# Loading an expert's first matrix in two transfers of 4 MB with runs of 32 KB instead of four of 2 MB with runs of 16 KB

## The chip, the cores and the metric

The kernel runs on one core of a Trainium2 chip. The metric is the device time of one execution in microseconds (us), the median of several runs of the whole program.

## The reference

One decoder layer on 256 tokens of width 1024, all in float32: RMSNorm, a token mixer of three kinds of heads, a residual, then RMSNorm, a mixture of 32 experts with the four best per token, a residual, and a last RMSNorm. The change lies in the experts. Cut to what matters:

```python
logits = xt @ w_router + b_router
top_val, top_idx = lax.top_k(logits, 4)
gate = jax.nn.softmax(top_val, axis=-1)
# for each expert e, on the tokens that chose it:
hh = xb @ w1[e] + b1[e]                       # w1[e]: 1024 x 2048, 8 MB
glu = jnp.minimum(hh[:, 0::2], 7.0)
lin = jnp.clip(hh[:, 1::2], -7.0, 7.0)
act = glu * jax.nn.sigmoid(1.702 * glu) * (lin + 1.0)
y   = act @ w2[e] + b2[e]                     # w2[e]: 1024 x 1024, 4 MB
# y times its gate is added to the token's row
```

Every expert's weights are read once, 12 MB each, some 400 MB in all.

## The kernel before, in words

The mixer takes the first 158 us or so. Then come n items, one per expert (32 here, numbered 0 to 31; more only if an expert got over 64 tokens). An item gathers its tokens, multiplies them by w1 ("up", lines L1553 to L1578), applies the activation, multiplies by w2 ("down", L1580 to L1595), and combines the result into `h`.

**Buffers.** `w1_ring` holds eight chunks of 1 MB, that is one whole w1. A chunk is the 128 rows of w1 that one accumulation step over the partitions takes; up runs over chunks 0 to 7, eight matmul records each (four matmuls, each recorded twice). `w2_ring` holds two w2 of 4 MB.

**Transfers.** All weights are issued by SP (SyncE), in program order, in one queue. `load_w1` (L377 to L383) issues four transfers of 2 MB, each for a pair of chunks, and waits ahead of each until TensorE has used that pair in the item before (`w1_used`, raised once per chunk). `load_w2` (L385 to L391) issues two of 2 MB, each after the down two items back is through with that half. In the program, items 4 to 17 are loaded in the order w1(i), w2(i+1), and from item 18 (`AHEAD = 18`) in the order w1(i), w2(i); at the switch w1(18) and w1(19) go out ahead of w2(19). The last item has its w1 in pairs and its w2 in quarters.

**Which rows a chunk has.** The view `w1_pair` deals the rows of w1 so that a partition holds rows that follow one another: with `j=2`, partition p has in pair a the rows 256a + 2p and 256a + 2p + 1, one run of 16 KB in HBM, and a pair's transfer reads one stretch of 2 MB. The tokens' columns must be dealt alike: `scaled_rows` on ScalarE (L715 to L719) writes the normalised tokens in that order, once; `row_gain` holds the norm's gain in that order.

**Order on TensorE** (`item`, `up`, `after_up`): bias matmuls, wait for `xe_ready`, up with a wait for `w1_in[k // 2]` ahead of chunks 0, 2, 4 and 6, then the gather of the next item, combine of the item before, transposes, down, and the next item's bias and up. The activation on VectorE waits for the item's whole up.

Of the kernel before, what the change touches and what calls it, by code (L numbers as in the profile page):

```python
# [71 lines left out]
def build(nc, x, norm_mix, w_in, b_fox_f, fox_gain, hgrn_lb, hgrn_gain, pool_w, pool_scale, w_out,  # L72
          norm_moe, w_router, b_router, w1, b1, w2, b2, norm_final, out):
    with ExitStack() as ctx:
# [155 lines left out]
        first_gain, moe_gain, ss_rest = cols(KC), cols(KC), cols(1)  # L230
        row_gain = cols(KC).rearrange("p (a j) -> p a j", j=2)

# [9 lines left out]
        wout_in = [sem(f"wout_in{n}") for n in range(4)]  # L242
        w1_in = [sem(f"w1_in{a}") for a in range(KC // 2)]
        first_in = [sem(f"first_in{k}") for k in range(KC)]
        early_in = [sem(f"early_in{k}") for k in range(EARLY + 1)]
# [57 lines left out]

        w1_v = w1[0].rearrange("e (a p j) n -> e p a j n", p=P, j=2)
        w1_pair = w1[0].rearrange("e (a p j) n -> e p a (j n)", p=P, j=2)
        w2_half = w2[0].rearrange("e (g p j) n -> e p g (j n)", p=P, j=4)
# [12 lines left out]
        def _(sp):  # L319
# [16 lines left out]
            sp.dma_start(row_gain, norm_moe[0].rearrange("(a p j) -> p a j", p=P, j=2)  # L336
                          ).then_inc(late_in, 16)
# [7 lines left out]
            for k in range(KC):  # L345
                if k == KC - 1:
                    sp.wait_ge(score_mm, FOX_H)
                    sp.wait_ge(score_max, FOX_H)
                    sp.wait_ge(lvl_taken, NL + 1)
                    sp.dma_start(w1_extra, w1_pair[1, :, 0, :]).then_inc(early_in[0], 16)  # L350
                sp.wait_ge(proj_done, 4 + k)
                sp.dma_start(w1_ring[:, k, :], w1_v[0, :, k // 2, k % 2, :]).then_inc(first_in[k], 16)
            sp.dma_start(w1_early[2], w1_v[1, :, 1, 0, :]).then_inc(early_in[2], 16)

# [22 lines left out]
            def load_w1(i):  # L377

                e = i % E
                for a in range(KC // 2):  # L380
                    sp.wait_ge(w1_used, KC * (i - 1) + 2 * a + 2)
                    sp.dma_start(w1_slots(a), w1_pair[bass.ds(e, 1), :, a, :].rearrange("e p n -> (e p) n")
                                 ).then_inc(w1_in[a], 16)  # L383

            def load_w2(i, b):  # L385
# [8 lines left out]
            def load_chunk(i, k, signal):  # L394

                sp.dma_start(w1_ring[:, k, :], w1_v[i, :, k // 2, k % 2, :]).then_inc(signal, 16)

            def load_pair(i, a):

                sp.dma_start(w1_slots(a), w1_pair[i, :, a, :]).then_inc(w1_in[a], 16)  # L400

# [17 lines left out]
            sp.wait_ge(w1_used, KC + 7)  # L419
            sp.dma_start(w1_extra, w1_pair[3, :, 0, :]).then_inc(early_in[0], 16)  # L420
            for g in range(2):
# [13 lines left out]
            with sp.Fori(2, AHEAD // 2) as j:  # L435
# [157 lines left out]
        def _(act):  # L593
# [223 lines left out]
        def _(dve):  # L817
# [338 lines left out]
            def gained(k, n, bank):  # L1156

                pairs = (n + 1) // 2
                gain = row_gain[:, k // 2:k // 2 + pairs, :].rearrange("p a j -> p (a j)")
                return dve.tensor_tensor(xe[:, k:k + n, :], psum[:, bank, k * SLOTS:(k + n) * SLOTS].rearrange(  # L1160
                    "p (k s) -> p k s", s=SLOTS), gain.unsqueeze(2).to_broadcast([P, n, SLOTS]), ALU.mult)

            def gathered(i):

                dve.wait_ge(gatherT_mm, i)
                gain = row_gain.rearrange("p a j -> p (a j)").rearrange("p (g q) -> p g q", g=2)
                dve.tensor_tensor(xe.rearrange("p (g q) s -> p g q s", g=2),
# [105 lines left out]
        def _(pe):  # L1273
# [297 lines left out]

            def up(i, b):
# [43 lines left out]

            def item(i, b, loaded, bias=False):

                up(i, b)
                after_up(i, b, loaded, bias)  # L1620
# [69 lines left out]
            after_up(3, 1, 32)  # L1690
            with pe.Fori(2, pairs - 2) as j:
                i = j * 2
# [7 lines left out]
            for k in range(KC - 2):  # L1700
                if k % 2 == 0:
                    pe.wait_ge(w1_in[k // 2], 16 * n - 48 if k == 0 else 16 * n - 16)
                up_chunk(k, w1_ring[:, k, :], False)
            pe.wait_ge(w1_in[3], 16 * n - 16)
            for q in range(2):
# [44 lines left out]
```

## Time and profile before

| | |
|---|---|
| median of 3 runs | 1083.89 us (1083.41 to 1085.5) |
| profiled execution, its own time | 1084.35 us |
| its span, first to last instruction | 1082.6 us |
| TensorE (PE) busy | 1006.1 us, 93% |
| bytes read from HBM | 420.61 MB, 389 GB/s over the span |
| VectorE, ScalarE, GpSimd busy | 28%, 13%, 4% |

A busy PE in the profile is not PE at its peak. The share of the DMA engines is a mean over the core's 16 engines; it can show slightly over 1 where two packets of an engine overlap. A record of a DMA issue tells how long after it the last byte's landing was signalled; that includes the time it stood behind earlier transfers. PEclk is the granted clock of TensorE in tenths, where 9 is 0.9 or more.

### The profile page before, as it was taken

The page shows a single profiled execution, that of the slowest core. Times are in us where ns is not written, and L with a number is a line of the kernel's source. Part 1 is how long each engine was busy: PE and PEld are TensorE (multiplying, and loading weights), DVE is VectorE, ACT ScalarE, POOL GpSimd, SP SyncE. Part 2 cuts the span into 40 slices and gives each one's busy share as a digit, 9 for nine tenths or more (in the row PEclk, how much of TensorE's full clock was granted, in tenths as well). Part 3 has the DMA queues.
Part 4 walks back from the last instruction along what each step waited for, and adds up shares of the span by engine and source line. Part 5 has one row for each costly group of instructions (what it writes and reads, how often), then busy time and mean ns, then how long its engine had stood idle before and what let it go on. Part 6 is the DMA issues. An engine that isn't in the chain of part 4 may idle for free.

```text
span 1082.6 us, 12396 instructions
## 1 busy us (share of the span) xinstructions
PE 1006.1 (93%) x4877; PEld 418.4 (39%) x4877; DVE 306.5 (28%) x613; ACT 145.0 (13%) x277; POOL 40.4 (4%) x102
## 2 busy tenths in 40 slices
PE   7999999999999999999999999999999999999996
PEld 6888653333333333332333333333333333323331
DVE  2774433222222222211122222222222222111223
ACT  3332130111111101100011111111111011000112
POOL 6040100000000000000000000000000000000000
PEclk9999999999999999999999999999999999999999
DMA  9942668999999999999999999999999999999994
GB/s 297 344 162 82 244 272 339 423 407 429 428 427 430 427 429 428 430 427 429 429 430 427 429 429 430 427 428 429 429 428 427 430 427 429 428 429 427 428 424 189
DMA packets 49354, 422.40 MB, mean 390 GB/s; under 512 B 10258, under 2 KB 21906, under 8 KB 23730
## 3 DMA queue, kind: packets, MB, share of 16 engines
q1 hardware_dynamic: 47554, 421.47, 93.9%
q10 hardware_dynamic: 1776, 0.60, 0.2%
q8 instruction: 17, 0.28, 0.1%
q14 instruction: 7, 0.06, 0.0%
HBM read 420.61 MB, written 1.05 MB: 389 GB/s over the span
## 4 chain that ended last, share of the span: by engine, by line
DMA 52%; PE 46%; DVE 1%; issue 1%; ACT 0%; POOL 0%; SPq 0%; DVEq 0%; POOLq 0%
DMA w_ring<-in_w_dram 52%; PE psum L1562 20%; PE psum L1314 7%; PE psum L1583 7%; PE psum L1441 3%; PE psum L1605 2%; PE psum L1529 1%; PE psum L1337 1%; PE psum L1278 1%; PE psum L1544 1%; PE psum L1359 1%; PE psum L1537 0%; PE psum L1520 0%; PE psum L1556 0%; PE psum L1708 0%
## 5 line engine op out<-in xcount | busy, mean ns | idle before, releaser
L1562 PE MATMUL psum<-w_ring,arena 128*64 128x512 f32 x1992 | 446.5, 595 | 54.0 <-DMA w_ring<-in_w_dram 52.9
L1562 PEld LDWEIGHTS psum<-w_ring,arena 128*64 128x64 f32 x1992 | 138.1, 136 | 343.6 <-issue 228.5
L1583 PE MATMUL psum<-w_ring,arena 128*64 128x512 f32 x1024 | 226.8, 595 | 2.5 <-ACT arena L754 0.5
L1134 DVE TENSOR_SCALAR arena<-psum 128x512 f32<-128x512 f32 x31 | 21.5, 692 | 642.8 <-PE psum L1562 642.8
L1583 PEld LDWEIGHTS psum<-w_ring,arena 128*64 128x64 f32 x1024 | 71.6, 137 | 137.1 <-issue 131.6
L763 ACT ACTIVATE arena<-arena 128x512 f32<-128x512 f32 x31 | 19.5, 630 | 512.0 <-DVE arena L1134 512.0
L1151 DVE TENSOR_TENSOR h<-h,psum 128x1024 f32<-128x1024 f32 x62 | 72.3, 1208 | 3.3 <-PE psum L1605 3.3
L1605 PE MATMUL psum<-arena 64*128 64x512 f32 x248 | 61.6, 615 | 0.0
L1529 PE MATMUL psum<-xn,arena 128*64 128x512 f32 x248 | 58.5, 592 | 0.0
L1314 PE MATMUL psum<-arena,w_ring 128*128 128x256 f32 x224 | 50.7, 382 | 0.0
L767 ACT ACTIVATE arena<-psum 128x512 f32<-128x512 f32 x32 | 19.1, 597 | 216.8 <-PE psum L1583 216.8
L1314 PEld LDWEIGHTS psum<-arena,w_ring 128*128 128x128 f32 x224 | 41.9, 190 | 6.5 <-issue 0.4
L1605 PEld LDWEIGHTS psum<-arena 64*128 64x128 f32 x248 | 21.3, 186 | 39.7 <-issue 39.7
L587 POOL TENSOR_TENSOR small<-small 128x1 f32<-128x1 f32 x2 | 0.4, 193 | 920.6 <-ACT arena L807 920.5
L1144 DVE TENSOR_TENSOR arena<-arena 128x512 f32<-128x512 f32 x31 | 32.7, 1056 | 1.1
L1529 PEld LDWEIGHTS psum<-xn,arena 128*64 128x64 f32 x248 | 17.9, 137 | 35.3 <-issue 35.3
L1314 PE MATMUL psum<-w_ring,arena 128*128 128x256 f32 x128 | 29.4, 382 | 0.0
L1441 PE MATMUL psum<-w_ring,arena 128*128 128x512 f32 x64 | 28.3, 594 | 0.0
L754 ACT ACTIVATE arena<-psum 128x512 f32<-128x512 f32 x32 | 19.2, 598 | 63.8 <-PE psum L1544 63.8
L1314 PEld LDWEIGHTS psum<-w_ring,arena 128*128 128x128 f32 x128 | 23.9, 190 | 3.8 <-issue 0.4
L1544 PEld LDWEIGHTS psum<-ident,arena 128*128 128x128 f32 x128 | 13.4, 140 | 24.9 <-DVE arena L1144 23.3
L1544 PE MATMUL psum<-ident,arena 128*128 128x128 f32 x128 | 21.0, 287 | 1.1 <-DVE arena L1144 1.1
(269 smaller groups left out, 558.3 us busy)
## 6 DMA issues: line engine op xcount, KB each, us to landing
w_ring<-in_w_dram SPq DMA_DIRECT2D x182, 2048.0 KB, 24.2
w_ring<-in_w_dram SPq DMA_DIRECT2D x15, 1024.0 KB, 6.9
w_ring<-in_w_in_dram SPq DMA_DIRECT2D x11, 1024.0 KB, 12.9
w_ring<-in_w_out_dram SPq DMA_DIRECT2D x4, 1024.0 KB, 12.1
arena<-in_w_dram SPq DMA_DIRECT2D x2, 2048.0 KB, 11.3
h<-in_x_dram SPq DMA_DIRECT2D x2, 512.0 KB, 4.0
arena<-in_w_dram SPq DMA_DIRECT2D x1, 1024.0 KB, 7.8
out_dram<-xn SPq DMA_DIRECT2D x2, 512.0 KB, 2.6
```

The source lines that it names most:

```text
L754: act.activation(actT, psum[:, 3, :].rearrange("p (j s) -> p j s", j=4), ACT.Copy).then_inc(actT_ready, 1)
L763: act.activation(sig, glu, ACT.Sigmoid, scale=ALPHA).then_inc(sig_ready, 1)
L1134: dve.tensor_scalar(glu, pairs[:, :, 0], LIMIT, None, ALU.min).then_inc(glu_ready, 1)
L1144: dve.tensor_tensor(act_r.rearrange("s (j p) -> s p j", j=4), lin.rearrange("s (p j) -> s p j", j=4), sig.rearrange("s (p j) -> s p j", j= ...
L1151: dve.tensor_tensor(h[:, c, :], h[:, c, :], psum[:, (6, 1)[c]:(8, 3)[c], :].rearrange("p a n -> p (a n)"), ALU.add).then_inc(put_added, 1)
L1314: last = pe.matmul(psum[:, n % 2, half * T:(half + 1) * T], lhs, rhs, start=k == 0, stop=k == KC - 1)
L1441: last = pe.matmul(psum[:, (0, 3)[c] + half, :], oT[k - k % 2][:, k % 2, c * P:(c + 1) * P], w2_ring[:, 1, WOUT_SLOT[k], half * 512:(half ...
L1529: last = pe.matmul(psum[g * SLOTS:(g + 1) * SLOTS, 0, :], pick[:, b, c, :], xn[:, c, g * 512:(g + 1) * 512], start=c == 0, stop=c == TC - 1)
L1544: last = pe.transpose(psum[:, 3, j * P:(j + 1) * P], act_r[:, j * P:(j + 1) * P], ident[:, :])
L1562: last = pe.matmul(psum[g * SLOTS:(g + 1) * SLOTS, 3 + q, :], xe[:, k, :], w[:, g * F + q * 512:g * F + (q + 1) * 512], start=False, stop= ...
L1583: last = pe.matmul(psum[g * SLOTS:(g + 1) * SLOTS, 5, :], actT[:, k % 4, (k // 4) * SLOTS:(k // 4 + 1) * SLOTS], w2_ring[:, b, k, g * 512: ...
L1605: last = pe.matmul(psum[:, (6, 1)[c] + g, :], comb[g * SLOTS:(g + 1) * SLOTS, c, :], y_sb[g * SLOTS:(g + 1) * SLOTS, :], start=start, stop ...
```

## The change

From item 18 to the last but one (30), w1 comes in two transfers of 4 MB, each for four chunks, and each issued after TensorE has used those four chunks in the item before. TensorE waits for a half ahead of chunks 0 and 4. For this a partition must hold four rows in succession, 4p to 4p + 3 of each 512: a run of 32 KB. The deal of rows is changed for all items, so the transfers by pair that remain (items 1 to 17, and 31) now read runs of 16 KB that lie 32 KB apart. The order in which transfers are issued, and the sizes and places of the buffers, stay. TensorE's loop over items is split in two, as its waits differ.

```diff
-        row_gain = cols(KC).rearrange("p (a j) -> p a j", j=2)
+        row_gain = cols(KC).rearrange("p (a j) -> p a j", j=4)
+        half_in = [sem(f"half_in{a}") for a in range(2)]
...
-        w1_v = w1[0].rearrange("e (a p j) n -> e p a j n", p=P, j=2)
-        w1_pair = w1[0].rearrange("e (a p j) n -> e p a (j n)", p=P, j=2)
+        w1_v = w1[0].rearrange("e (a p j) n -> e p a j n", p=P, j=4)
+        w1_pair = w1[0].rearrange("e (a p h j) n -> e p a h (j n)", p=P, h=2, j=2)
+        w1_half = w1[0].rearrange("e (a p j) n -> e p a (j n)", p=P, j=4)
...
-                    sp.dma_start(w1_slots(a), w1_pair[bass.ds(e, 1), :, a, :].rearrange("e p n -> (e p) n")
+                    sp.dma_start(w1_slots(a), w1_pair[bass.ds(e, 1), :, a // 2, a % 2, :].rearrange("e p n -> (e p) n")
...
+            def load_w1_halves(i):
+
+                e = i % E
+                for a in range(2):
+                    sp.wait_ge(w1_used, KC * (i - 1) + 4 * a + 4)
+                    sp.dma_start(w1_ring[:, 4 * a:4 * a + 4, :].rearrange("p k n -> p (k n)"),
+                                 w1_half[bass.ds(e, 1), :, a, :].rearrange("e p n -> (e p) n")
+                                 ).then_inc(half_in[a], 16)
...
-            load_w1(AHEAD)
-            load_w1(AHEAD + 1)
+            load_w1_halves(AHEAD)
+            load_w1_halves(AHEAD + 1)
             load_w2(AHEAD + 1, 1)
             with sp.Fori(AHEAD // 2 + 1, pairs - 1) as j:
                 i = j * 2
-                load_w1(i)
+                load_w1_halves(i)
                 load_w2(i, 0)
-                load_w1(i + 1)
+                load_w1_halves(i + 1)
                 load_w2(i + 1, 1)
-            load_w1(n - 2)
+            load_w1_halves(n - 2)
             load_w2(n - 2, 0)
             load_w1(n - 1)
...
-                act.activation(xn[:, c, :].rearrange("t (a j p) -> t a p j", j=2, p=P),
-                               h[:, c, :].rearrange("t (a p j) -> t a p j", j=2, p=P), ACT.Copy,
+                act.activation(xn[:, c, :].rearrange("t (a j p) -> t a p j", j=4, p=P),
+                               h[:, c, :].rearrange("t (a p j) -> t a p j", j=4, p=P), ACT.Copy,
...
                 for k in range(KC):
-                    if k % 2 == 0:
+                    if halves and k % 4 == 0:
+                        pe.wait_ge(half_in[k // 4], 16 * i - 16 * AHEAD + 16)
+                    elif not halves and k % 2 == 0:
                         pe.wait_ge(w1_in[k // 2], 16 * i - 32 if k == 0 else 16 * i)
...
-            with pe.Fori(2, pairs - 2) as j:
+            with pe.Fori(2, AHEAD // 2) as j:
+                i = j * 2
+                item(i, 0, 8 * i + 16, halves=False)
+                item(i + 1, 1, 8 * i + 16, halves=False)
+            with pe.Fori(AHEAD // 2, pairs - 2) as j:
```

## Rows read from the trace of the kernel before

**Rows 1.** The page: 40 equal slices of the span, and the chain by engine.

```profile
PEclk9999999999999999999999999999999999999999
DMA  9942668999999999999999999999999999999994
GB/s 297 344 162 82 244 272 339 423 407 429 428 427 430 427 429 428 430 427 429 429 430 427 429 429 430 427 428 429 429 428 427 430 427 429 428 429 427 428 424 189
DMA 52%; PE 46%; DVE 1%; issue 1%; ACT 0%; POOL 0%; SPq 0%; DVEq 0%; POOLq 0%
```

**Rows 2.** The chain in order of time, two items late in the run: start, us, what.

```profile
825.19 25.49 DMA w_ring<-in_w_dram
...
850.72 3.68 PE psum L1562 x16
...
854.55 25.48 DMA w_ring<-in_w_dram
```

**Rows 3.** Busy time by stretch; the first line names the columns.

```profile
core 0: us, PE busy (x) PEld busy (x) DVE busy (x) ACT busy (x) POOL busy (x), PEclk, DMA share, GB/s
688.00:766.70 78.70, 78.45 (x380) 28.59 (x378) 20.68 (x37) 8.42 (x15) 0.00 (x0) 1.00 1.01 429
766.70:796.00 29.30, 26.85 (x130) 9.26 (x128) 7.15 (x13) 2.81 (x5) 0.00 (x0) 1.00 1.01 429
1070.00:1075.00 5.00, 3.56 (x16) 0.99 (x12) 1.39 (x3) 1.27 (x4) 0.00 (x0) 1.00 0.00 0
1075.00:1080.00 5.00, 0.00 (x0) 0.00 (x0) 3.80 (x6) 3.33 (x9) 2.53 (x6) 0.79 0.21 87
```

**Rows 4.** DMA packets in the stretches 24:36, 36:46 and 400:600 us.

```profile
DMA packets 4153, 4.20 MB, mean 350 GB/s; under 512 B 63, under 2 KB 4152, under 8 KB 4152
...
DMA packets 2134, 3.30 MB, mean 330 GB/s; under 512 B 111, under 2 KB 1650, under 8 KB 2133
...
DMA packets 5887, 85.72 MB, mean 429 GB/s; under 512 B 655, under 2 KB 655, under 8 KB 655
```

**Rows 5.** TensorE in order of time, items 18 and 19: start, us, engine, line, what.

```profile
670.87 7.32 PE L1562 MATMUL psum<-w_ring,arena 128*64 128x512 f32 x32
679.42 3.65 PE L1562 MATMUL psum<-w_ring,arena 128*64 128x512 f32 x16 [1.24 <-DMA w_ring<-in_w_dram]
684.31 3.65 PE L1562 MATMUL psum<-w_ring,arena 128*64 128x512 f32 x16 [1.24 <-DMA w_ring<-in_w_dram]
...
700.30 13.91 PE L1562 MATMUL psum<-w_ring,arena 128*64 128x512 f32 x64
```

**Rows 6.** TensorE's weight loads, item 18: the record that waited for pair 1.

```profile
674.52 0.20 PEld L1562 LDWEIGHTS psum<-w_ring,arena 128*64 128x64 f32 x4 [0.94 <-DMA w_ring<-in_w_dram]
```

**Rows 7.** SP's issue of w1(18), w1(19) (x8), then w2(19) (x2).

```profile
645.22 43.11 SPq L382 DMA_DIRECT2D w_ring<-in_w_dram  x8
688.38 0.91 SPq L390 DMA_DIRECT2D w_ring<-in_w_dram  x2
```

**Rows 8.** From issue to landing: line L352 (1 MB each), then line L375 (2 MB each).

```profile
DMA to landing us min/median/max: 5.0/5.1/7.2
...
DMA to landing us min/median/max: 7.7/10.9/14.0
```

**Rows 9.** ScalarE's strided copy L717, and TensorE's first use of it.

```profile
L717 ACT ACTIVATE xn<-h,small x2: 2089/2094/2100, 147.7 to 155.4; 128x1024 f32<-128x1024 f32 x2
...
159.08 1.97 PE L1520 MATMUL psum<-arena,xn 128*128 128x64 f32 x16 [0.45 <-DVE arena L1115]
```

**Rows 10.** The chain, items 30 and 31 and down(31); last, a row of TensorE's timeline.

```profile
1026.86 0.04 issue
...
1057.53 3.65 PE psum L1708 x16
...
1064.49 7.11 PE psum L1583 x32
...
1052.65 3.65 PE L1562 MATMUL psum<-w_ring,arena 128*64 128x512 f32 x16 [2.52 <-DMA w_ring<-in_w_dram]
```

More of the change, by code:

```diff
@@ L335, in _ @@
                 sp.dma_start(w2_ring[:, 1, slot:slot + 2, :], w_out_v[:, 2 * n:2 * n + 2, :]).then_inc(wout_in[n], 16)
-            sp.dma_start(row_gain, norm_moe[0].rearrange("(a p j) -> p a j", p=P, j=2)
+            sp.dma_start(row_gain, norm_moe[0].rearrange("(a p j) -> p a j", p=P, j=4)
                           ).then_inc(late_in, 16)
@@ L349, in _ @@
                     sp.wait_ge(lvl_taken, NL + 1)
-                    sp.dma_start(w1_extra, w1_pair[1, :, 0, :]).then_inc(early_in[0], 16)
+                    sp.dma_start(w1_extra, w1_pair[1, :, 0, 0, :]).then_inc(early_in[0], 16)
                 sp.wait_ge(proj_done, 4 + k)
-                sp.dma_start(w1_ring[:, k, :], w1_v[0, :, k // 2, k % 2, :]).then_inc(first_in[k], 16)
-            sp.dma_start(w1_early[2], w1_v[1, :, 1, 0, :]).then_inc(early_in[2], 16)
+                sp.dma_start(w1_ring[:, k, :], w1_v[0, :, k // 4, k % 4, :]).then_inc(first_in[k], 16)
+            sp.dma_start(w1_early[2], w1_v[1, :, 0, 2, :]).then_inc(early_in[2], 16)
             sp.wait_ge(b1_part, 3)
@@ L394, in load_chunk @@
             def load_chunk(i, k, signal):
-                sp.dma_start(w1_ring[:, k, :], w1_v[i, :, k // 2, k % 2, :]).then_inc(signal, 16)
+                sp.dma_start(w1_ring[:, k, :], w1_v[i, :, k // 4, k % 4, :]).then_inc(signal, 16)
             def load_pair(i, a):
-                sp.dma_start(w1_slots(a), w1_pair[i, :, a, :]).then_inc(w1_in[a], 16)
+                sp.dma_start(w1_slots(a), w1_pair[i, :, a // 2, a % 2, :]).then_inc(w1_in[a], 16)
             for a in (2, 3):
@@ L419, in _ @@
             sp.wait_ge(w1_used, KC + 7)
-            sp.dma_start(w1_extra, w1_pair[3, :, 0, :]).then_inc(early_in[0], 16)
+            sp.dma_start(w1_extra, w1_pair[3, :, 0, 0, :]).then_inc(early_in[0], 16)
             for g in range(2):
@@ L1156, in gained @@
             def gained(k, n, bank):
-                pairs = (n + 1) // 2
-                gain = row_gain[:, k // 2:k // 2 + pairs, :].rearrange("p a j -> p (a j)")
+                gain = row_gain.rearrange("p a j -> p (a j)")[:, k:k + n]
                 return dve.tensor_tensor(xe[:, k:k + n, :], psum[:, bank, k * SLOTS:(k + n) * SLOTS].rearrange(
@@ L1165, in gathered @@
                 dve.wait_ge(gatherT_mm, i)
-                gain = row_gain.rearrange("p a j -> p (a j)").rearrange("p (g q) -> p g q", g=2)
+                gain = row_gain
                 dve.tensor_tensor(xe.rearrange("p (g q) s -> p g q s", g=2),
@@ L1570, in up_start, with up @@
                 pe.wait_ge(xe_ready, i + 1)
-            def up(i, b):
+            def up(i, b, halves):
                 up_start(i, b)
                 for k in range(KC):
-                    if k % 2 == 0:
+                    if halves and k % 4 == 0:
+                        pe.wait_ge(half_in[k // 4], 16 * i - 16 * AHEAD + 16)
+                    elif not halves and k % 2 == 0:
                         pe.wait_ge(w1_in[k // 2], 16 * i - 32 if k == 0 else 16 * i)
@@ L1615, in gated_bias, with item @@
                                   b2_sb[:, half * 512:(half + 1) * 512], start=True, stop=False)
-            def item(i, b, loaded, bias=False):
-                up(i, b)
+            def item(i, b, loaded, halves=True, bias=False):
+                up(i, b, halves)
                 after_up(i, b, loaded, bias)
@@ L1701, in _ @@
                 if k % 2 == 0:
-                    pe.wait_ge(w1_in[k // 2], 16 * n - 48 if k == 0 else 16 * n - 16)
+                    pe.wait_ge(w1_in[k // 2], 16 * AHEAD - 32 if k == 0 else 16 * AHEAD)
                 up_chunk(k, w1_ring[:, k, :], False)
-            pe.wait_ge(w1_in[3], 16 * n - 16)
+            pe.wait_ge(w1_in[3], 16 * AHEAD)
             for q in range(2):
```

## The prediction, before the run

> **What bounds the kernel now.** I read the page's slices first [rows 1]. From the eighth slice on the DMA engines are busy throughout and move 427 to 430 GB/s, at every stage of the experts; before that there are slices of 82 and 162 GB/s. The chain agrees: it is half DMA, and late in the run it goes round a fixed loop: TensorE finishes a pair of chunks, SP issues the next transfer, and 25.49 us later it lands and TensorE starts on it at once [rows 2]. One such transfer is 2 MB, and the 25 us are not its own: the queue ahead of it holds some four others. The reader should see in that number a queue that is never empty, not a slow transfer. An item's 12 MB (12.58 million bytes) at 428.5 GB/s take 29.37 us, and that is the step from one loop to the next (825.19 to 854.55 [rows 2]). TensorE could go faster: after the switch in order at item 18 it runs 78.7 us with no pause (78.45 busy [rows 3]), which is three items at 26.2 us, w2(19) having been put behind w1(19); when that lead is used up it waits again, 26.85 busy of 29.3 [rows 3]. So in items 18 to 30 the time is bytes over rate. Only two things count: how fast the engines move a byte, and whether the queue ever runs dry.
>
> **The change, part by part.**
>
> *Longer runs.* Where the engines are full, the rate gives the time per packet. In the stretch 400:600 there are 5887 - 655 = 5232 packets of 16 KB [rows 4]: 200 us x 16 engines / 5232 = 611.6 ns each. In 24:36 nearly all are of 1 KB: 12 x 16 / 4153 = 46.2 ns for 1011 B on average. The line through the two has a slope of 36.78 ns per 1000 B and leaves 9.0 ns that do not depend on the size. Two packets of 16 KB made into one save that once. A 4 MB transfer is 128 packets of 32 KB, 8 per engine, so it saves 72 ns; items 18 to 30 have 26 of them, so 208 x 9.0 ns = **1.87 us**. The short packet per engine that signals a landing is inside these numbers: the 611.6 ns hold an eighth of one, and halving the transfers drops it in the same proportion. No row shows a packet over 16 KB. Below, the saving is nothing, if the chip cuts the run at 16 KB; above, I take the stretch 36:46, 160 us / 2134 = 75.0 ns for 1546 B, which leaves 19.1 ns and 4.0 us, but it has 4 KB rows and small transfers mixed in and the engines less full. I take 9.0, as the stretch with one size is the nearest to what is asked.
>
> The Trainium skill (DMA: Bandwidth & Descriptors, section "Why small descriptors are slow") puts the fixed part of a packet at about 3 cycles, at the 850 MHz of its bandwidth section some 3.5 ns. By that, as an estimate, the 208 packets would save 0.7 us; the two stretches of this trace ask for more than twice as much.
>
> *Coarser transfers: does the queue run dry?* The slots of a half come free only when four chunks are used, and TensorE can start on chunk 0 only when all four have landed. I follow items 18 to 20 from [rows 5, 6], leaving the saving out. Before, pair 0 of item 18 was there at 670.87, pair 1 at 674.5, pair 2 at 679.4, pair 3 at 684.3, 4.89 us apart. Now half 0 is there at 674.5 and half 1 at 684.3. Two chunks take 3.65 us after a wait, four 7.1.
> - Up(18): chunks 0 to 3 end at 681.6 (before at 678.2). SP issues half 0 of item 19 at about 681.75. With an empty queue a transfer lands 5.0 us after issue for 1 MB and 7.7 for 2 MB [rows 8]; less 2.45 and 4.9 for the bytes, that is 2.6 to 2.8 us. So this half can't count as queued before 684.35 to 684.55; what is ahead of it lands at 684.3. Hole: 0.1 to 0.3 us. This is the narrow place, as w2(19) is not yet issued [rows 7]. Before, pair 0 was issued at 674.5 and had 10 us of transfers ahead.
> - Chunks 4 to 7 end at 691.4, half 1 of item 19 goes out at 691.55, half 0 lands at 694.2: 691.55 + 2.7 = 694.25, level. Both transfers of w2(19) follow at once.
> - From the end of an up to the next up is 12.3 us (684.31 + 3.65 to 700.30 [rows 5]). Up(19) starts at 703.7, its first half is through at 710.7, and half 0 of item 20 is issued at 710.85; w2(19) lands at 684.3 + 6 x 4.89 = 713.7, and 710.85 + 2.7 = 713.55. No hole. From here TensorE gains 3 us an item on the transfers until it waits for them, and what is queued at an issue grows to some 12 us.
>
> So the queue loses **0.2 us** once. Lower bound 0, upper 0.6 (both places at 2.8, with 0.1 us on each step).
>
> The Trainium skill (DMA: Bandwidth & Descriptors, "Anatomy of one DMA") puts the fixed part at about 2.0 us for each DMA; by that there is no hole at all, where the rows give 2.6 to 2.8.
>
> *TensorE's later start.* It finishes an up 3.4 us later than before relative to the landing of the last byte. In the steady state that costs nothing: 7.1 (half 1) + 12.3 + 6.9 (half 0) = 26.3 us, and half 1 comes every 29.2; two waits of 1.24 become one of about 2.8. At the end it must be made up. Half 1 of item 30 lands where pair 3 did, at 1026.86 less the saving [rows 10]; 7.1 + 12.3 + 6.9 + 3.4 us later, at 1056.6, chunks 0 to 5 of item 31 are through, and its last pair lands at 1057.49. TensorE waits for it still, with 0.9 us to spare, so the whole tail moves with the transfers and nothing is lost. Without this cover it would cost up to 3.4 us. down(i) needs w2(i), which is there some 5 us before in the worst case.
>
> *Rows dealt in fours.* L717 is a copy with strided writes, 2.09 us, twice [rows 9]; its count of elements stays and so does the kind of stride: zero. It ends 1.6 us before the gather that reads it (155.4 + 2.1 = 157.5 against 159.08), so only a price over 3.7 us would show. The gain's multiply keeps its shape. The pair transfers of items 1 to 17 now read 16 KB every 32 KB; L352 reads 8 KB every 16 KB and lands 1 MB alone in 5.0 us, against 7.7 for 2 MB in a stretch [rows 8], so spacing costs nothing visible: zero (bound below).
>
> *Issue and code.* Two issues less per item on SP, 26 in all, off the path, as SP waits for TensorE. TensorE's second loop is new code once; the waits of 1.2 us at item 18 cover it.
>
> **Sum.** 1084.35 - 1.87 + 0.2 = 1082.68 us for the profiled execution (span 1082.6 becomes 1080.9). It lies 0.46 above the median of the runs; against that, 1083.89 - 1.67 = **1082.2 us**, 0.15% less. Its own range is 1081.5 to 1083.0. What this kernel's measurement can tell from no change is about 0.2%, 2.2 us, so this counts as within.
>
> **The rivals.**
> 1. *Nothing saved:* the chip moves a 32 KB run in pieces of 16 KB, or the fixed part is hidden at that size. For it: the packets of these stretches add up to slightly more than their time (share 1.01 [rows 3]), so ends overlap. Against: two sizes lie on one line with 9 ns left. Time 1083.89 + 0.2 = 1084.1. Chance 0.14.
> 2. *More saved* than 9 ns a packet, up to the 4.0 us of the upper stretch, or a longer run also evens out the engines: 1083.9 - 3.4 = 1080.5. For it: nothing but the bound. Chance 0.16.
> 3. *Slower: TensorE's clock falls in a pause that the change makes.* The granted clock stays at its full level of 2.4 GHz through every slice [rows 1] and through waits of up to 2.52 us [rows 10]. After the last matmul, near 1074.3, it falls to one half: 0.79 over 1075:1080 means 2.1 of 5 us at half, so about 3.6 us after TensorE stopped [rows 3]. The change makes a pause of 3.4 us ahead of up(18) (671.1 to 674.5 [rows 5, 6]) and of 2.8 in later items. If the clock were at half when up(18) starts, its first four chunks take 3.5 to 7.1 us longer, half 0 of item 19 is issued as much later, and the queue, with nothing in it, stands still for that long: 1082.2 + 3.5 to + 7.1 = 1085.7 to 1089.3, at 1087 in the middle. It makes the kernel slower by over 0.2% from 3.9 us on. In later items the slack of 2.8 us takes most of it. Against: 3.4 is under 3.6. Chance 0.08.
> 4. *Slower: spaced reads.* If 16 KB every 32 KB came slower, w1 of items 1 to 17 (17 x 19.6 = 333 us) would pay 3.3 us for each 1%; from 1.2% it outweighs the saving by more than 0.2%. At 2% the time is 1088.8. Against it is the 5.0 us above. Chance 0.05. The Trainium skill (DMA: Bandwidth & Descriptors, "Latency and other measured facts") reports a loss for row pitches of large powers of two, from 512 KiB up; 32 KB is far below, and no row here has such a pitch.
>
> **How the numbers follow.** Forecast 0.57, rivals 0.14, 0.16, 0.08, 0.05. Of the forecast's own share a third could be read as over 0.2% faster, since 1082.2 is 0.5 us from that border. Faster: 0.19 + 0.14 = 0.33. Slower: 0.06 + 0.04, and 0.03 for what I have not seen: 0.13. Within: 0.54. The range from 1080.4 to 1085.6 takes in the forecast, rival 1, nearly all of rival 2 and the mild end of rival 3, and leaves out about 0.15.
>
> **What would show it.** Right: 32 KB packets near 1214 ns of rate each, that is a rate of some 430.5 GB/s over whole items after 23 against 428.5; an item period of 29.23 us there; one wait for half 1 per item of 2.5 to 3 us, none for a pair; no dip in the DMA share near 684, 694 and 713 us beyond 0.3 us in all; items before 18 at 29.37 us; the last pair of item 31 still waited for. Wrong: an unchanged period after item 23 (rival 1); a slice near 684 with a share under 0.9 and a granted clock under 1 (rival 3); a period over 29.4 before item 18 (rival 4); TensorE not waiting at item 31's last pair, by which the later start would have come out at the end.

## The result, and the profile after

The changed kernel takes 1087.19 us (median of 20 runs, 1083.85 to 1089.09), the kernel before, timed beside it, 1083.58 (20 runs, 1082.77 to 1085.89). The ratio, taken over the single runs, is 1.0025, with a 95% interval of 1.0018 to 1.0032: slower by 2.7 us (the two medians lie 3.6 us apart), where 1.7 us less was forecast, and outside the range (up to 1085.6). A second timing, below (e15), gave 1.0021 (1.0012 to 1.0031). The profiled execution took 1088.2 us, its span is 1086.5 against 1082.6.

The page of the changed kernel, beside [rows 1]: granted clock, share and rate of the DMA engines in 40 slices, and the chain by engine.

```profile
PEclk9999999999999999999999999999999999998999
DMA  9942668999999999999999999899999999999994
GB/s 297 341 161 91 254 251 335 425 401 428 428 428 428 427 430 428 429 429 427 430 426 428 430 428 437 366 435 429 436 428 428 436 428 428 434 423 431 425 426 179
...
PE 51%; DMA 46%; DVE 1%; issue 0%; ACT 0%; POOL 0%; SPq 0%; DVEq 0%; POOLq 0%
```

Three things differ from before. The slice from 679 to 706 us has 366 GB/s where all its neighbours have 426 to 437. The slice from 978 to 1005 has a granted clock under 0.9. And the chain, which was half DMA, is now more TensorE than DMA. I follow them in this order.

**The queue stood still at the switch.** Busy time by stretch, changed kernel (columns as in [rows 3]):

```profile
core 0: us, PE busy (x) PEld busy (x) DVE busy (x) ACT busy (x) POOL busy (x), PEclk, DMA share, GB/s
672.00:682.00 10.00, 6.58 (x28) 1.95 (x24) 0.00 (x0) 0.60 (x1) 0.00 (x0) 0.83 0.99 426
682.00:692.00 10.00, 9.10 (x44) 2.85 (x42) 0.00 (x0) 0.00 (x0) 0.00 (x0) 1.00 0.72 282
992.00:1065.00 73.00, 72.93 (x354) 25.56 (x350) 15.39 (x29) 6.63 (x12) 0.00 (x0) 1.00 1.00 424
976.00:992.00 16.00, 16.00 (x56) 6.40 (x54) 6.12 (x8) 2.21 (x4) 0.00 (x0) 0.79 1.02 440
```

The first two of these stretches in the kernel before:

```profile
672.00:682.00 10.00, 8.71 (x40) 2.55 (x38) 0.00 (x0) 0.00 (x0) 0.00 (x0) 1.00 1.01 429
682.00:692.00 10.00, 8.76 (x42) 2.94 (x39) 3.92 (x5) 1.23 (x2) 0.00 (x0) 1.00 1.01 431
```

The share falls from 1.01 to 0.99 and 0.72: 0.2 + 2.9 = 3.1 us of 16 idle engines. The view of the DMA engines of the changed kernel over 682:702, in 40 slices of half a microsecond, shows where:

```profile
DMA  3303000941391994919669393993919949197693
GB/s 131 131 0 131 0 0 0 852 131 66 131 852 66 655 393 197 786 66 786 262 262 721 131 852 131 393 655 131 852 66 590 459 197 786 66 721 328 262 721 131
DMA packets 245, 7.05 MB, mean 352 GB/s; under 512 B 30, under 2 KB 30, under 8 KB 30
```

A packet is counted in the slice in which it starts, and lasts 1.2 us; hence the zeros further right. From 682.0 to 684.0 only six packets of 32 KB start (131 GB/s over half a microsecond is two), then none before the slice from 685.5 on, where the next transfer begins. Yet TensorE is told of half 1 of item 18 only at 685.53. TensorE in order of time, items 18, 21, 22 and 23:

```profile
675.88 8.78 PE L1572 MATMUL psum<-w_ring,arena 128*64 128x512 f32 x32 [3.42 <-DMA w_ring<-in_w_dram]
685.57 7.09 PE L1572 MATMUL psum<-w_ring,arena 128*64 128x512 f32 x32 [0.90 <-DMA w_ring<-in_w_dram]
...
766.60 7.09 PE L1572 MATMUL psum<-w_ring,arena 128*64 128x512 f32 x32 [2.16 <-DMA w_ring<-in_w_dram]
...
795.82 8.78 PE L1572 MATMUL psum<-w_ring,arena 128*64 128x512 f32 x32 [2.64 <-DMA w_ring<-in_w_dram]
...
825.03 7.09 PE L1572 MATMUL psum<-w_ring,arena 128*64 128x512 f32 x32 [1.05 <-DMA w_ring<-in_w_dram]
```

Both parts of the loss are in the first two rows. The first half of up(18) takes 8.78 us where the same 32 records take 7.09: TensorE waited 3.42 us ahead of it and its clock fell to 1.2 GHz for the 3.4 us from 677.2 on, which costs 1.7 us. So half 0 of item 19 was issued at 684.7. Its first packets start from 685.7 on, one engine after the other up to 686.6, in the mean at 685.9. And the engines had no bytes left by then: of half 1 the first engine was through at 681.6 and the last at 685.0, as the packets' ends tell, and in the mean they were through at 682.9. From 682.9 to 685.9 are 3.0 us, which is the hole.

**The loop is faster, as forecast.** The chain of the changed kernel, items 21 to 23 and 28:

```profile
745.25 21.30 DMA w_ring<-in_w_dram
766.55 0.04 issue
766.60 7.11 PE psum L1572 x32
...
773.87 21.91 DMA w_ring<-in_w_dram
795.77 0.04 issue
...
949.23 21.93 DMA w_ring<-in_w_dram
971.16 0.04 issue
971.20 8.53 PE psum L1572 x32
979.73 1.72 PE psum L1539 x8
981.45 4.18 PE psum L1626 x8
985.62 3.72 PE psum L1617 x8
```

From the landing at 766.55 (item 21) to that at 971.16 (item 28) are seven items: 29.23 us each. Before it was 29.36 (825.19 to 854.55 [rows 2]).

**From item 28 on TensorE sets the time.** After 971.20 the chain has no DMA row up to down(31); 992 to 1065 is 72.93 us busy of 73, where it was 66.38 before:

```profile
992.00:1065.00 73.00, 66.38 (x316) 22.98 (x314) 18.13 (x29) 7.32 (x14) 0.00 (x0) 1.00 1.00 425
```

In item 28 the clock fell twice, at 970.7 for 3.4 us and at 984.4 for 6.8 us (0.79 over 976 to 992). By the first, half of up takes 8.53 us instead of 7.1; by the second, L1626 takes 4.18 where it was 3.63, L1617 3.72 where it was 1.92, and the short matmuls behind them 0.8 us more. The last pair of item 31, which TensorE waited for at 1057.49 before [rows 10], now lies there when it comes, at 1061.6.

**The account**, by the last landing of an item's w1 (before, after) and the end of up(31):

| | before | after | difference |
|---|---|---|---|
| w1(18) complete | 684.27 | 685.53 | +1.26 |
| w1(21) complete | 762.57 | 766.55 | +3.98 |
| w1(28) complete | 968.13 | 971.16 | +3.03 |
| end of up(31) | 1061.18 | 1065.03 | +3.85 |
| span | 1082.6 | 1086.5 | +3.9 |

(762.57 is 791.94, the landing in the chain of before, less 29.37.) Between 18 and 21: +2.7. Between 21 and 28: -0.95, seven items' saving. From there to the end +0.8, where two and a half more items should have given back 0.35: TensorE's bound costs 1.2 us.

The +2.7 is not simply the hole of 3.1 less three items' saving of 0.14, though the sum comes out so. Each of the 16 engines signals its own part of a transfer, and a transfer counts as landed with the last of them. The trace has the signals. Half 1 of item 18 has them from 682.10 to 685.53, 3.4 us apart; half 0 of item 19, behind the hole, from 696.28 to 696.99, 0.7 apart, as all engines had started anew together. So the last engine, which alone sets the landing, lost only 696.99 - 685.53 - 9.72 = 1.7 us in the hole. At 702.6 one packet of instructions was fetched, and half 1 of item 19, complete at 708.13, has one engine 1.4 us behind all others. 1.7 + 1.4 - 0.4 = 2.7. The packet follows in all eight profiles that have the hole (changed, e2, e3, e5, e7 to e9, e15), and in all of them the signals, 0.5 to 1.5 apart before it, are 1.7 to 2.4 apart behind it. In e1, which has the packets (696.4 and 722.3) but no hole, the signals were 3.7 apart already and are 3.9 behind them. No run here has the hole without the packet.

The +1.26 ahead of item 18 is another thing: at 155 us, before the first expert, the clock falls too. The kernel before, then the changed one:

```profile
155.51 2.40 PE L1506 MATMUL psum<-wr_sb,ident 128*128 128x256 f32 x10
...
154.78 4.09 PE L1516 MATMUL psum<-wr_sb,ident 128*128 128x256 f32 x10
```

This happens in most of the profiles below, in e2 too, which has the rows dealt as before, and not in those of e1, e3, e6, e11 and e13. In the six profiles without it w1(18) is complete at 682.2 to 684.3, in the eleven with it at 684.2 to 686.1. The kept profile of the kernel before is one of the few of that kernel with hardly a fall: its mean granted clock is 0.998, while 100 of the 109 executions of the kernel before that were timed beside the experiments have 0.992 to 0.997. So such falls are no part of the change, and a reason to judge by all executions: those of one and the same kernel lie 3 to 5 us apart. Without it the profile gives +2.7 us, as much as the ratio.

### The profile page after: what moved, and what is told of

The parts are those of the page before. It is cut to its first block, busy times and chain, and to the rows that moved or that the text cites. A ratio compares the mean times of both kernels' runs of the same rounds, so it can differ in the third digit from the quotient of the medians.

```text
span 1086.5 us, 12304 instructions
## 1 busy us (share of the span) xinstructions
PE 1015.8 (93%) x4877; PEld 423.4 (39%) x4877; DVE 306.7 (28%) x613; ACT 144.9 (13%) x277; POOL 40.3 (4%) x102
## 4 chain that ended last, share of the span: by engine, by line
PE 51%; DMA 46%; DVE 1%; issue 0%; ACT 0%; POOL 0%; SPq 0%; DVEq 0%; POOLq 0%
DMA w_ring<-in_w_dram 46%; PE psum L1572 24%; PE psum L1324 7%; PE psum L1595 7%; PE psum L1451 3%; PE psum L1617 2%; PE psum L1539 1%; PE psum L1347 1%; PE psum L1554 1%; PE psum L1288 1%; PE psum L1369 1%; PE psum L1547 0%; PE psum L1566 0%; PE psum L1626 0%; PE psum L1516 0%
## 5 line engine op out<-in xcount | busy, mean ns | idle before, releaser
L1572 PE MATMUL psum<-w_ring,arena 128*64 128x512 f32 x1992 | 451.3, 604 | 49.7 <-DMA w_ring<-in_w_dram 48.8
L1572 PEld LDWEIGHTS psum<-w_ring,arena 128*64 128x64 f32 x1992 | 141.0, 138 | 341.9 <-issue 246.5
L1595 PEld LDWEIGHTS psum<-w_ring,arena 128*64 128x64 f32 x1024 | 71.6, 137 | 137.0 <-issue 131.4
L1617 PE MATMUL psum<-arena 64*128 64x512 f32 x248 | 63.4, 631 | 0.0
L1617 PEld LDWEIGHTS psum<-arena 64*128 64x128 f32 x248 | 21.8, 190 | 40.8 <-issue 40.8
```

The source lines that it names most:

```text
L1572: last = pe.matmul(psum[g * SLOTS:(g + 1) * SLOTS, 3 + q, :], xe[:, k, :], w[:, g * F + q * 512:g * F + (q + 1) * 512], start=False, stop= ...
L1595: last = pe.matmul(psum[g * SLOTS:(g + 1) * SLOTS, 5, :], actT[:, k % 4, (k // 4) * SLOTS:(k // 4 + 1) * SLOTS], w2_ring[:, b, k, g * 512: ...
L1617: last = pe.matmul(psum[:, (6, 1)[c] + g, :], comb[g * SLOTS:(g + 1) * SLOTS, c, :], y_sb[g * SLOTS:(g + 1) * SLOTS, :], start=start, stop ...
```

## The experiments

All ratios are to the kernel before, timed beside each group (e1 to e4, e5 to e8, e9 to e12, e13 to e15; medians 1084.66, 1085.24, 1084.87 and 1084.43 us, 21 to 35 runs), with 95% intervals; they are taken over the single runs and can differ from the quotient of two medians by up to 0.001. Diffs are against the changed kernel unless said otherwise. "Bytes" is the time in which the DMA engines brought the 256th to the 416th million bytes, counted from the packets: 373.55 us before, 375.07 in the changed kernel. It leaves out what happened ahead of item 18 and in the tail, and it is a mean over the engines, where a landing waits for the last of them.

**e1: the new deal of rows alone.** Transfers by pair everywhere, runs of 16 KB 32 KB apart.

```diff
-            load_w1_halves(AHEAD)
-            load_w1_halves(AHEAD + 1)
+            load_w1(AHEAD)
+            load_w1(AHEAD + 1)
...
-            def item(i, b, loaded, halves=True, bias=False):
+            def item(i, b, loaded, halves=False, bias=False):
```

> The changed kernel with its deal of rows in fours, but w1 in four transfers of 2 MB for all items, waited for by pair as before (16 KB runs, 32 KB apart). Theory A (the deal is free, all the loss is from the halves): equal to the kernel before within 0.1%, item period 29.37 us before and after item 18, granted clock 1.00 in the experts. Theory B (reads 32 KB apart are slower): period above 29.37, time at least 1.3 us more, as item 17 of the changed kernel ended 1.4 us later than before.

Measured: 1085.25 us, 1.0004 (0.9995 to 1.0013); bytes 373.92, item period 29.37. The deal costs nothing that can be measured.

**e2: the coarser grain alone**, as an edit of the kernel before: transfers of 2 MB with 16 KB runs stay, but two are issued together and waited for together in items 18 to 30.

```diff
+                for a in range(KC // 2):
+                    if a % 2 == 0:
+                        sp.wait_ge(w1_used, KC * (i - 1) + 2 * a + 4)
...
+                    if coarse and k % 4 == 0:
+                        pe.wait_ge(w1_in[k // 2], 16 * i - 32 if k == 0 else 16 * i)
+                        pe.wait_ge(w1_in[k // 2 + 1], 16 * i)
```

> The kernel before (deal in twos, 2 MB transfers, 16 KB runs), but from item 18 to 30 two pairs are issued together once four chunks are used, and TensorE waits for two pairs at once. Theory A (the coarser grain makes TensorE pause for about 3 us in one piece, the granted clock falls to half for a stretch, and SP issues late where the queue is short): slower than the changed kernel by the 1.9 us of longer runs that it lacks, about 1089, with falls of the clock in items 18 to 30 and a dip of the DMA share near 684 us. Theory B (the 4 MB transfers or 32 KB packets are what costs): no dip, no falls, 1083.6.

Measured: 1089.77 us, 1.0042 (1.0029 to 1.0056); bytes 378.29. Its stretches at the switch:

```profile
672.00:682.00 10.00, 6.46 (x18) 2.21 (x20) 0.00 (x0) 0.16 (x1) 0.00 (x0) 0.66 0.99 419
682.00:692.00 10.00, 10.00 (x48) 3.73 (x46) 0.00 (x0) 0.00 (x0) 0.00 (x0) 1.00 0.63 234
```

The clock was at half for longer than in the changed kernel (0.66 against 0.83), and the idle time is 3.8 us in the second stretch alone. So the loss belongs to the grain: when transfers are issued and waited for, not their size or their runs. Here it has nothing to set against it, and the kernel comes out slower than the changed one (1.0042 in five runs against 1.0025 and 1.0021; the intervals touch).

**e3: the pauses filled with matmuls** that write an unused part of PSUM: seven ahead of item 18, five in each of items 22 to 30.

```diff
+            def busy(i, count):
+                pe.wait_ge(y_ready, i)
+                for _ in range(count):
+                    pe.matmul(psum[0:SLOTS, 5, :], ident[:, 0:SLOTS], xn[:, 0, 0:512], start=True, stop=True)
...
+                    if fill and k == 4:
+                        busy(i, fill)
```

> The changed kernel with TensorE kept busy in the pauses: 7 matmuls of no use ahead of item 18 and 5 between chunks 3 and 4 in items 22 to 30, about 0.43 us each. Theory A (the clock's falls cause the loss): granted clock 1.00 from item 18 to the end, hole in the queue near 684 us at most 0.3 us, about 1.9 us saved by the runs: 1081.9. Theory B (the loss is structural, the hole in the queue opens by the coarse grain at full clock too, and the clock only goes with it): hole of about 2 us and more, 1083.5 to 1084.5.

Measured: 1100.5 us, 1.0154 (1.0135 to 1.0173). A miss of mine in the size. Five of these matmuls, in the timeline of this kernel,

```profile
823.15 4.03 PE L1586 MATMUL psum<-xn,ident 128*64 128x512 f32 x9
```

take over 4 us, 0.86 each, where the same shape takes 0.43 when two in succession go to different halves of the PSUM rows, as `up` does. That is more than the pause of 2.8 us, and TensorE became the bound in every item. The granted clock was 0.997, with one fall among the experts, in item 21, which has no fillers. So filling held the clock here; of its worth this run tells nothing. In e5, e8 and e9 below it fell once, near 984, with fillers in the same item.

**e4: halves from item 22 on.** Pairs stay where the queue is thin.

```diff
+HALVES = 22
...
-            with pe.Fori(2, AHEAD // 2) as j:
+            with pe.Fori(2, HALVES // 2) as j:
```

> The changed kernel with halves from item 22 instead of 18, so that the narrow place behind the switch of order is passed with pairs. 9 items save 9 x 0.144 = 1.3 us. Theory A (two losses: the hole at items 18 and 19, and the falls of the clock in later pauses that make TensorE the bound at the end): no hole, so 3 us less than the changed kernel less 0.6 us of savings lost, about 1084.5; clock falls still in items 23 to 30. Theory B (only the fall in the long pause ahead of item 18 matters): 1083.58 - 1.3 = 1082.3.

Measured: 1084.39 us, 1.0000 (0.9991 to 1.0009); bytes 372.67. Without the four items at the switch the loss is gone.

**e5, e6, e7, e8: lighter fillers**, alternating halves of the PSUM rows (0.43 us each), in four places: ahead of 18 and in 22 to 30 (e5); in 22 to 30 with halves from 22 on (e6); ahead of 18 alone (e7); in 22 to 30 alone (e8).

```diff
+                for m in range(count):
+                    g = m % 2
+                    pe.matmul(psum[g * SLOTS:(g + 1) * SLOTS, 5, :], ident[:, 0:SLOTS], xn[:, 0, 0:512], start=True,
+                              stop=True)
...
+            busy(AHEAD, 7)
```

> The changed kernel with 7 matmuls of no use ahead of item 18 and 5 between chunks 3 and 4 of items 22 to 30, now alternating between the two halves of the PSUM partitions as the up matmuls do (0.43 us each, where the earlier fillers took 0.86 us and made TensorE the bound). Theory A1 (the clock's falls are the whole loss): clock at full level from item 18 on, hole in the queue near 684 us of 0.2 us, time 1.7 us under before. Theory A2 (an issue of 4 MB into a short queue lands 3.8 us later than its bytes take, not 2.7, so the hole opens at full clock too): hole of 1.2 to 2.5 us, time from 0.7 us under to 0.5 us over before.

> Halves from item 22 on, with 5 fillers (0.43 us each) between chunks 3 and 4. Both causes are away: no narrow place, no long pause. Theories A1 and A2: 1.3 us under before (9 items of 0.144 us), clock at full level in items 23 to 30, item period 29.23 us there, the last pair of item 31 waited for. If it is not under before, something else in the halves costs.

> The changed kernel with the 7 light fillers ahead of item 18 only. The queue's hole at items 18 and 19 is then that of full clock, the later falls stay. A1: hole 0.2 us, the later falls cost some 1.2 us at the end (TensorE becomes the bound from item 28 on): 0.5 us under before. A2: hole 1.2 to 2.5 us, so 0.5 to 1.8 us over before.

> The changed kernel with the light fillers in items 22 to 30 only. The pause ahead of item 18 is left, and with it the chance that the clock falls there; the end is free of falls. Hole as in the changed kernel (3 us by its profile), end moved with the transfers: 1 us over before, 1 to 2.5 us under the changed kernel.

Measured:

| | us | ratio | bytes, us |
|---|---|---|---|
| e5 | 1089.39 | 1.0036 (1.0022 to 1.0049) | 375.99 |
| e6 | 1085.41 | 1.0008 (0.9997 to 1.0019) | 372.38 |
| e7 | 1087.0 | 1.0018 (1.0009 to 1.0027) | 374.73 |
| e8 | 1088.86 | 1.0036 (1.0024 to 1.0048) | 375.90 |

e7 came out near what its second theory expected, the other three 2 us and more slower than expected. The one that tells most is e7, at the switch:

```profile
672.00:682.00 10.00, 9.80 (x47) 4.09 (x49) 0.00 (x0) 0.15 (x1) 0.00 (x0) 1.00 0.95 410
682.00:692.00 10.00, 8.10 (x39) 2.52 (x37) 0.00 (x0) 0.00 (x0) 0.00 (x0) 1.00 0.84 331
```

The clock is 1.00 throughout, and the engines still stand for 0.6 + 1.7 = 2.3 us. The fillers ran 0.7 us into the time of up(18), so 1.6 would be left without that. The hole of 3.1 us is thus about half the grain and half the clock (1.7). In time the clock's half is small: w1(21) is complete 80.7 us after w1(18), against 81.0 in the changed kernel and 78.3 before, and the ratios (1.0018 against 1.0021 and 1.0025) can't be told apart. The fillers in items 22 to 30 helped nowhere: in items 29 and 30, where TensorE has no pause left, they put about 2.5 us each on the path, and e5 has no DMA wait after 971.44.

**e9, e10, e11, e12.** e9: four light fillers, in items 22 to 28 alone. e10: the queue is covered at the switch, as the first half of w2(19) is issued ahead of w1(19). e11: both. e12: halves from item 20 on, with the fillers of e9.

```diff
-            def load_w2(i, b):
+            def load_w2(i, b, parts=(0, 1)):
...
+            load_w2(AHEAD + 1, 1, (0,))
             load_w1_halves(AHEAD + 1)
-            load_w2(AHEAD + 1, 1)
+            load_w2(AHEAD + 1, 1, (1,))
```

> The changed kernel with 4 light fillers (1.7 us) between chunks 3 and 4 of items 22 to 28 alone, none ahead of 18, none in items 29 and 30, where the bias matmuls of item 28 have already used up TensorE's slack. Theory A2 (the hole behind items 18 and 19 comes from late issue, and grows with a fall of the clock; the falls from 22 on only cost at the end): the hole is left, 2 to 3.5 us; no fall from 22 to 28; end not bound by TensorE. 0 to 1.5 us over before.

> The changed kernel with one transfer (2 MB, the first half of w2 of item 19) issued ahead of w1 of item 19 instead of behind it, so 4.9 us more stand in the queue when half 0 of item 19 is issued late. No fillers. Theory A2: no hole of over 0.6 us near 684, whatever the clock does there; what is left are the falls from item 21 on, which cost up to 1.2 us at the end: 1 us under before to level. Theory C (the hole comes from the 4 MB transfers themselves): the hole stays.

> Both: the queue covered and 4 light fillers in items 22 to 28. Theory A2: bytes are never late, clock at full level through items 22 to 28, 1.3 to 1.9 us under before. If it is level with before, the saving of the longer runs is eaten by something that neither cure reaches.

> Halves from item 20 on only (items 18 and 19 in pairs, so that the narrow place is passed as before), with the 4 light fillers in items 22 to 28. Theory A2: no hole, 11 items save 1.6 us; 1.0 to 1.6 us under before, within 0.3 us of the kernel with the queue covered.

| | us | ratio | bytes, us |
|---|---|---|---|
| e9 | 1085.97 | 1.0012 (1.0002 to 1.0023) | 376.03 |
| e10 | 1084.23 | 0.9999 (0.9989 to 1.0009) | 373.78 |
| e11 | 1084.63 | 1.0001 (0.9990 to 1.0012) | 373.53 |
| e12 | 1085.55 | 1.0002 (0.9991 to 1.0013) | 372.13 |

In e10 the stretch at the switch is full, and a smaller hole opens behind it, where half 0 of item 20 is issued at 712.5:

```profile
682.00:692.00 10.00, 9.07 (x44) 2.91 (x42) 0.00 (x0) 0.00 (x0) 0.00 (x0) 1.00 1.03 436
708.00:718.00 10.00, 10.00 (x48) 3.42 (x46) 0.00 (x0) 0.00 (x0) 0.00 (x0) 1.00 0.87 349
```

One transfer moved in the queue brings the kernel from 1.0025 to 0.9999 with every transfer of 4 MB still in place. That is the direct test of what happens at the switch as the cause. Its sizes agree in part: the engines still stand for 1.9 us in 660:720, where it was 3.1, and the bytes come 1.3 to 1.6 us sooner, but w1(21) is complete 79.1 us after w1(18), 2.0 sooner than in the changed kernel. The two ratios lie 2.4 and 2.8 us apart, give or take 1.4. Its clock fell at 677.1 as in the changed kernel; behind a full queue that costs nothing at the switch. e9 has the hole (share 0.62 over 682:692), but its last pair was waited for again, 0.84 us at 1061.3: with the fillers only where there is a pause, the end is bound by transfers as before. That would be the 1.2 us of the tail; the ratios of e9 and of the changed kernel (1.0012, 1.0021 to 1.0025) lie so, but their intervals overlap.

**e13, e14: halves in items 20 to 27 alone**, pairs again from 28 on, with and without fillers in 22 to 27; **e15: the changed kernel once more**, unedited.

```diff
-            item(n - 4, 0, 8 * n - 16, bias=True)
+            item(n - 4, 0, 8 * n - 16, bias=True, halves=False, turn=HALVES)
```

> Halves in items 20 to 27 only, items 28 to 31 in pairs as before, 4 light fillers in items 22 to 27. 8 items save 8 x 0.144 = 1.15 us. If the two causes are the whole of it: 0.8 to 1.2 us under before, 0.1%, the transfers' lead kept to the end, the tail after the last bytes as in the kernel before. If something else costs: level with before or over.

> The same without fillers. The clock falls in the pauses of items 22 to 27, TensorE has slack there: as e13 within 0.3 us, if the falls cost only at the end. If falls cost also where TensorE has slack, 1 us or more over e13.

> The changed kernel again, for the size of the loss in the same call: 2 to 3.5 us over before.

| | us | ratio | bytes, us |
|---|---|---|---|
| e13 | 1085.16 | 0.9999 (0.9989 to 1.0008) | 372.71 |
| e14 | 1085.26 | 1.0001 (0.9992 to 1.0010) | 372.59 |
| e15 | 1087.25 | 1.0021 (1.0012 to 1.0031) | 375.39 |

e14 has clock falls at 794.0, 852.0 and 940.8, e13 one at 761.0, and bytes and time agree: a fall in items 21 to 27 costs nothing that shows. The bytes of e12 to e14 come 0.8 to 1.4 us sooner than before, a little less than 8 or 11 items at 0.14 us ask for (1.2 and 1.6), and the time doesn't show it. Part of an answer is in the end of e14,

```profile
1059.76 3.65 PE L1734 MATMUL psum<-w_ring,arena 128*64 128x512 f32 x16 [1.26 <-DMA w_ring<-in_w_dram]
```

2.2 us later than in the kernel before (1057.53 [rows 10]), of which 1.8 were there before item 18. Another is in the queues over 660:980. The kernel before,

```profile
DMA packets 9413, 137.11 MB, mean 428 GB/s; under 512 B 1045, under 2 KB 1045, under 8 KB 1045
```

has no packet of instructions there; e14 has:

```profile
DMA packets 7139, 137.56 MB, mean 430 GB/s; under 512 B 791, under 2 KB 791, under 8 KB 791
...
q8 instruction: 4, 0.07, 0.1%
q14 instruction: 1, 0.01, 0.0%
```

Each such packet of 16 KB keeps one engine for 0.9 to 1.1 us. If it is the engine that is last anyway, every landing behind it comes later by about as much. The signals of the 16 engines show it, in one profile of each kernel:

| | w1(18) to the end of w1(30), us | by the items' saving | signals apart, w1(18) | w1(30) |
|---|---|---|---|---|
| before | 342.6 | | 2.9 | 2.9 |
| e6 | 341.3 | 341.3 | 3.2 | 3.1 |
| e12 | 342.5 | 341.0 | 3.3 | 4.9 |
| e13 | 343.0 | 341.4 | 2.5 | 4.2 |
| e14 | 342.9 | 341.4 | 3.3 | 4.9 |

In e12 to e14 the landings come 1.5 to 1.6 us later than the saving asks for, and the signals have moved apart by as much, in steps that stand right behind a packet of instructions (at 1007.6 in e12; at 972.5 in e13; at 779.7 and 987.2 in e14). In e6 four packets of 16 KB passed without such a step, and the whole saving is there. So in these profiles the saving is eaten by one engine that falls behind. That the split of TensorE's loop makes it so was not tried by a run.

## Why the prediction was wrong

1. **Longer runs save 9.0 ns per packet (1.87 us): right.** A half lands 9.72 us after the half before it, 1215 ns for each of an engine's 8 packets, where 1214 was forecast, and the period of 29.23 us is the one named. The line through two stretches of different packet sizes was good enough to go one octave beyond them. By the Trainium skill's 3 cycles (DMA: Bandwidth & Descriptors, "Why small descriptors are slow") the estimate was 0.7 us for all thirteen items; seven alone show 0.95, and the measurement decides.
2. **The queue's hole of 0.2 us (0 to 0.6): this step failed.** It was 3.1 us in the profile, and the runs with and without it differ by 0.2% (e4 and e10 against e15). The step set the issue of the next half, plus 2.7 us, against the *landing* of what was ahead. But a landing is signalled by the last of 16 engines, and here they ended 3.4 us apart; in the mean they were through 2.6 us ahead of the signal (682.9 against 685.53). As long as more is queued this spread costs nothing, since an early engine goes on with the next transfer. Where nothing is queued, each engine idles from its own end to the first packet of the next transfer, in the mean 1.2 us after its issue. Put right, the sum is 0.2 + 2.6 - (2.7 - 1.2) = 1.3 us, against 1.6 in e7; the clock's fall adds 1.7 (rival 3). A sign of it was in the trace of before: the signals of its pair 3 of item 18 come from 681.38 to 684.27, 2.9 us apart, with the engines busy throughout (1.01). The spread belongs to a queue that has long been full, not to the size of a transfer. The Trainium skill (DMA: Bandwidth & Descriptors, section "Why a DMA increments its semaphore by 16 and not by 1") says that the engines finish independently and only the full count means that all landed; this trace agrees, with the 3.4 us.
3. **TensorE's later start costs nothing: half wrong.** The slack in items 21 to 27 was there as worked out: waits of 2.2 to 2.6 us, and of 1.1 in items 23, 25 and 27, each behind an item in which the clock fell and took the rest. At the end it failed. The step let TensorE wait for half 1 of item 30 and go on from there with 0.9 us to spare. But in item 28, which also has L1626 (3.63 us before), the clock was at half from 970.7 and again from 984.4: with L1572, L1626, L1617 and the short matmuls TensorE lost 1.4 + 0.55 + 1.8 + 0.8 us. It came to half 1 of item 30 at 1032.0, and that had landed at 1029.7: 2.3 us late, less the 0.9 to spare is 1.4, and 1.2 is what the account has. That the medians pay this 1.2 is not shown: e9 against the changed kernel leaves it open. Near 980 the clock falls in twelve of the sixteen profiles of changed kernels, that of e1 too, where pairs leave more slack behind it.
4. **The deal of rows: right**, 1.0004 (0.9995 to 1.0013) in e1. L717 (L728 in the changed kernel) takes 2067 to 2079 ns.
5. **Issue: right. Code: not quite.** TensorE's second loop brings two packets of instructions into 660:980 (at 702.6 and 727.9) where there were none. The prediction let TensorE's waits cover them, but what they hold up is a DMA engine: behind the first, one engine is 1.4 us late and every landing with it. Alone, in e1, they cost nothing that shows (1.0004).
6. **Rival 3** had one half of it: the clock falls in the pause ahead of up(18), its first half takes longer and the queue stands still, 1085.7 to 1089.3 us, at a chance of 0.08. I weighed it wrongly: I held the fall to need 3.6 us without work, from the end of the kernel. In all seven profiles that have the pause of some 3.4 us and no filler in it the clock fell: inside the pause in e11, e8, e2 and e9 (at 672.5, 673.2, 674.3 and 674.5), and at 676.6 to 677.2, with the work on since 675.8 to 676.1, in e10, e15 and the changed kernel; and later about pauses of 2.6. The price was wrong too, 3.5 to 7.1 us, where the fall took 1.7 us of up(18) in the changed kernel: that 1087.19 lies in this rival's range is luck. That it doesn't decide alone is shown by e7, with no fall there and at 1.0018, and by e10, with the fall and at 0.9999: what decides is the empty queue, with what follows it on the last engine. Rivals 1 and 4 are out by the period (29.23) and by e1.

No version here beats the kernel before. e4, e6 and e10 to e14 come level with it, 0.9999 to 1.0008.

Open: whether the executions behind the medians of e12 to e14 lose their saving as the profiled ones do, by one late engine; what a kernel with the halves but without the second loop's code would take; what makes the clock fall at 155 and near 980 in most profiles; how often the fall ahead of item 18 lasts 6.8 us (e2, e8, e9) instead of 3.4.

## What to carry to other kernels

When a transfer is made twice as large in a ring of fixed size, its issue moves later by the work of the chunks that were added, and the margin runs from the moment the new transfer's packets can start (here 0.9 to 1.9 us after its issue) to each engine's own last byte of what is queued, which lies up to 3.4 us before that of the last engine. Look for the one place where the queue is thinnest, a switch of order above all, and keep the fine grain or an extra transfer there. A slack of under 1 us at the end of a chain is no cover for a fall of the clock, which costs 1.7 us. And bytes that come sooner in the mean help only if the slowest engine's come sooner too.

## What the runs showed that I had not expected

- The granted clock fell to 1.2 GHz for 3.4 us at a time about the end of single waits of 2.6 to 3.4 us (at 677.2, 796.7, 854.7, 912.7, 970.7 in the changed kernel; the waits ended at 675.9, 795.8, 854.2, 912.7, 971.2, so it can be on either side). The last four are two items apart: behind a fall the next wait is only 1.1 us, and at that wait the clock stayed. A wait of 2.6 doesn't always bring a fall (e14 has none at 910.7), and it fell without a wait as well (at 155, and at 984.4 with TensorE busy since 971.2). The profile of the kernel before, with two waits of 1.24 us per item and one of 2.52 [rows 5, 10], held it up to 1077.9; most of its other executions, by their mean clock, did not. A fall costs the work in it 1.7 us. The Trainium skill (TensorE: Matmul & The Clock Gate, "Why this matters for your kernels") advises against idle gaps over about 3 us; here the clock fell about gaps of 2.6, and the measurement decides.
- The 16 engines end one transfer of 4 MB up to 3.4 us apart, and one of 2 MB in the kernel before 2.9 us. In a queue that stays full the distance is kept for hundreds of us; a pause of the queue takes it down to 0.7.
- A float32 matmul of 128x512 takes 0.86 us when its neighbours go to the same half of the PSUM rows, and 0.43 when they alternate.
- A packet of instructions of 16 KB keeps a full DMA engine for 0.9 to 1.1 us, against 0.61 for 16 KB of weights, and can set one engine, and with it every later landing, back by 0.6 to 1.6 us.
